# Four-tile A and eight-tile doubling in a hybrid attention and RWKV-7 layer, with some chunk work at other places of the order

## The edit

A and the doubling handle even and odd chunks at the same time. Odd chunks have the two heads of a pair on swapped halves of the partitions (rows_of), and units are stored in another order (place_of). The matmuls of A now alternate between four tiles of 64 by 64 of the PE array in place of two; Y1 and U1 between eight tiles of 32 by 32 in place of four; U2 and Y2 between four in place of two; T1, which computed a product for each of the two blocks before, computes the one that is used, on four tiles. T1 and Y2 have one bank each for all units. The scatter of the inverted blocks becomes 24 transfers in place of 16, u_inv first, each with its own semaphore. In ORDER the doubling jobs are whole, and gram, R, SA and St of some chunks stand at other places.

```diff
@@ -93,21 +93,21 @@
     ("w", "ga", 1),
     ("w", "ga", 2), ("vT", 0), ("rks",),
     ("w", "ga", 3), ("on", "dve", "lo", 19), ("on", "dve act", "take", "ga"),
-    ("w", "aq", 0), ("t_out",), ("on", "dve", "lo", 20), ("bonus", 0), ("bonus", 1), ("scatter", 0),
-    ("w", "aq", 1), ("gram", 0), ("scatter", 1),
-    ("w", "aq", 2), ("on", "dve", "lo", 22), ("scatter", 2),
-    ("w", "aq", 3), ("rot", "aq", 0), ("rot", "aq", 1), ("scatter", 3),
+    ("w", "aq", 0), ("t_out",), ("on", "dve", "lo", 20), ("bonus", 0), ("bonus", 1), ("scatter", 0, 0), ("scatter", 0, 1),
+    ("w", "aq", 1), ("gram", 0), ("scatter", 1, 0),
+    ("w", "aq", 2), ("on", "dve", "lo", 22), ("scatter", 1, 1), ("scatter", 1, 2),
+    ("w", "aq", 3), ("rot", "aq", 0), ("rot", "aq", 1), ("scatter", 1, 3),
     ("w", "ak", 0),
-    ("w", "ak", 1), ("Y1", 0), ("Y1", 1),
-    ("w", "ak", 2), ("T1", 0), ("U1", 0), ("qT", 0), ("qT", 1),
-    ("w", "ak", 3), ("T1", 1), ("U1", 1), ("rot", "ak", 0), ("Y2", 0),
-    ("w", "av", 0), ("U2", 0), ("R", 0), ("rot", "ak", 1),
-    ("w", "av", 1), ("SA", 0), ("vT", 1), ("bT", 1), ("Y2", 1), ("kT", 0), ("kT", 1), ("S", 0), ("gram", 1),
-    ("w", "av", 2), ("norm", 0), ("norm", 1), ("St", 0), ("Yc", 0), ("U2", 1),
-    ("w", "av", 3), ("take", "av"), ("PT", 0), ("PT", 1), ("S", 1), ("norm", 2), ("norm", 3), ("R", 1),
-    ("w", "gb", 0), ("vT", 2), ("bT", 2), ("SA", 1), ("gram", 2), ("PV", 0), ("PT", 2), ("PT", 3), ("St", 1), ("S", 2), ("Yc", 1),
+    ("w", "ak", 1), ("Y1",), ("qT", 0),
+    ("w", "ak", 2), ("on", "pe", "T1"), ("qT", 1), ("U1",), ("on", "dve", "T1"),
+    ("w", "ak", 3), ("rot", "ak", 0), ("Y2",),
+    ("w", "av", 0), ("U2",), ("R", 0), ("rot", "ak", 1),
+    ("w", "av", 1), ("SA", 0), ("vT", 1), ("bT", 1), ("gram", 1), ("kT", 0), ("kT", 1), ("S", 0),
+    ("w", "av", 2), ("norm", 0), ("norm", 1), ("St", 0), ("Yc", 0),
+    ("w", "av", 3), ("take", "av"), ("R", 1), ("PT", 0), ("PT", 1), ("S", 1), ("norm", 2), ("norm", 3),
+    ("w", "gb", 0), ("SA", 1), ("vT", 2), ("bT", 2), ("gram", 2), ("PV", 0), ("PT", 2), ("PT", 3), ("St", 1), ("S", 2), ("Yc", 1),
     ("w", "gb", 1), ("R", 2), ("norm", 4), ("norm", 5), ("PV", 1), ("vT", 3),
-    ("w", "gb", 2), ("SA", 2), ("PT", 4), ("PT", 5), ("gram", 3), ("St", 2), ("S", 3), ("PV", 2), ("Yc", 2), ("norm", 6), ("norm", 7),
+    ("w", "gb", 2), ("SA", 2), ("PT", 4), ("PT", 5), ("gram", 3), ("S", 3), ("St", 2), ("PV", 2), ("Yc", 2), ("norm", 6), ("norm", 7),
     ("w", "gb", 3), ("R", 3), ("take", "gb"), ("PT", 6), ("PT", 7), ("SA", 3), ("var", 0), ("rstd", 0),
...
@@ -163,6 +163,9 @@
             elif item[0] in ("gram", "SA", "S"):
                 for par in range(2):
                     put((item[0], 2 * item[1] + par), "aux")
+            elif item[0] in ("Y1", "U1", "U2"):
+                for odd in range(2):
+                    put((item[0], odd), "aux")
             else:
                 put(item, "aux")
...
+        def rows_of(c, par):
+            at = 64 * (par ^ c % 2)
+            return slice(at, at + 64)
+
+        def place_of(c):
+            return c % 2 * TT + c // 2
+
...
@@ -492,13 +503,21 @@
                 elif item[0] == "scatter":
                     sp.wait_ge(tu_zero, 2)
                     sp.wait_ge(s_t_out, 16)
-                    for dst, src in ((t_inv, 0), (u_inv, 1)):
-                        for par in range(2):
-                            for b in (item[1],):
-                                u0, row, col = (par * 4 + b) * UNITS, 64 * par + BASE * b, BASE * (b if src else b % 2)
-                                sp.dma_start(dst[row:row + BASE, :, col:col + BASE],
-                                             t_scratch[u0:u0 + UNITS, src, :].rearrange("u (i j) -> i u j", i=BASE)
-                                             ).then_inc(s_scatter, 16)
+                    for par in range(2):
+                        if item[1] == 0:
+                            for b in (2 * item[2], 2 * item[2] + 1):
+                                u0, row, col = (par * 4 + b) * UNITS, 64 * par + BASE * b, BASE * b
+                                sp.dma_start(u_inv[row:row + BASE, :, col:col + BASE],
+                                             t_scratch[u0:u0 + UNITS, 1, :].rearrange("u (i j) -> i u j", i=BASE)
+                                             ).then_inc(s_scatter_u, 16)
+                        else:
+                            b = item[2]
+                            for odd in range(2):
+                                u0, row, col = (par * 4 + b) * UNITS, 64 * par + BASE * (b ^ 2 * odd), BASE * (b % 2)
+                                us = slice(8 * odd, 8 * odd + 8)
+                                sp.dma_start(t_inv[row:row + BASE, us, col:col + BASE],
+                                             t_scratch[u0 + us.start:u0 + us.stop, 0, :].rearrange("u (i j) -> i u j", i=BASE)
+                                             ).then_inc(s_scatter_t, 16)
...
@@ -686,15 +705,18 @@
                     copy_out(item, prT[:, a[0] % 2, :], lambda b: b[:, 0:3 * P])
                 elif kind == "PV":
                     act.wait_ge(ya_done, a[0] + 1)
+                    taken(act, "U2", 0)
                     taken(act, "U2", 1)
                     A(y_hi[:, a[0], :], banks[PLACE[item][0]][:, 0:SEQ], ACT.Copy).then_inc(ya_hi, 1)
                 elif kind in ("Y1", "Y2"):
                     act.wait_ge(s_const, 16)
                     if kind == "Y2":
-                        copy_out(item, y_sb[:, 8 * a[0]:8 * a[0] + 8, 2 * BASE:C], filled32)
+                        copy_out(item, y_sb[:, :, 2 * BASE:C], lambda b: b[:, :].rearrange("p (u c) -> p u c", c=2 * BASE))
                     else:
                         act.wait_ge(y_zero, 1)
-                        copy_out(item, y_sb[:, 8 * a[0]:8 * a[0] + 8, BASE:2 * BASE], filled16, scale=cn("row_mask")[:, 0:1])
+                        for odd in range(2):
+                            copy_out(("Y1", odd), y_sb[:, 8 * odd:8 * odd + 8, BASE:2 * BASE], filled16,
+                                     scale=cn("row_mask")[:, 0:1])
...
@@ -914,7 +936,7 @@
                     for cc in range(2):
                         for par in range(2):
                             src = bank[64 * cc:64 * cc + 64, 0:TT * P].rearrange("p (t a s) -> p t a s", a=PAIRS, s=32)
-                            dst = nrm[64 * par:64 * par + 64, :].rearrange("p (t b a) -> p t b a", t=TT, b=2)
+                            dst = nrm[rows_of(cc, par), :].rearrange("p (b t a) -> p t b a", t=TT, b=2)
                             ins = V.tensor_scalar(dst[:, :, cc, :], src[:, :, :, par], 1e-24, -1.0, ALU.max, ALU.mult)
                     empty(ins, item)
                     taken(dve, "nT")
@@ -922,7 +944,7 @@
                 elif kind == "R":
                     c = a[0]
                     bank = full_bank(dve, item)
-                    d = d_neg[:, c * PAIRS:(c + 1) * PAIRS].unsqueeze(2).to_broadcast([P, PAIRS, C])
+                    d = d_neg[:, place_of(c) * PAIRS:(place_of(c) + 1) * PAIRS].unsqueeze(2).to_broadcast([P, PAIRS, C])
                     empty(V.tensor_tensor(r_neg[:, :, :], pairs_v(bank), d, ALU.mult), item)
...
@@ -1013,27 +1035,31 @@
                     dve.wait_ge(ya_hi, p + 1)
                     empty(V.tensor_tensor(y_lo[:, p, :], y, y_hi[:, p, :].bitcast(f32), ALU.subtract), item)
                 elif kind in ("T1", "U1", "U2"):
-                    half = a[0]
                     if kind == "T1":
 
-                        b, turn = PLACE[("U1", half)]
-                        dve.wait_ge(filled[b], turn + 1)
-                    bank = full_bank(dve, item)
-                    us = slice(8 * half, 8 * half + 8)
-                    if kind == "T1":
-                        d = t_inv[:, us, 0:BASE]
-                        ins = V.tensor_tensor(d, filled16(bank), d, ALU.add)
-                    elif kind == "U1":
+                        taken(dve, "U1", 0)
+                        taken(dve, "U1", 1)
+                        bank = full_bank(dve, item)
+                        for odd in range(2):
+                            for par in range(2):
+                                r = rows32(par, odd)
+                                d = t_inv[r, 8 * odd:8 * odd + 8, 0:BASE]
+                                product = bank[r, 8 * odd * BASE:8 * (odd + 1) * BASE].rearrange("p (u c) -> p u c", c=BASE)
+                                ins = V.tensor_tensor(d, product, d, ALU.add)
+                        empty(ins, item)
+                        return
+                    for odd in range(2):
+                        bank, us = full_bank(dve, (kind, odd)), slice(8 * odd, 8 * odd + 8)
                         for par in range(2):
-                            for b in range(2):
-                                r = rows32(par, b)
-                                d = u_inv[r, us, 2 * BASE * b + BASE:2 * BASE * b + 2 * BASE]
```

(172 more changed lines are left out.)

## The computation

```python
def reference(x, norm_gain, w_in, ...):
    u = rms_norm(x, norm_gain)                     # x: 256 tokens x 1024
    p = u @ w_in                                   # q, k, v, gate of A; r, k, v, w, a, gate of B
    y_a = moba_attention(rotary(q), rotary(k), v)  # 8 heads of 64, causal over 256 tokens
    y_a = y_a * silu(gate_a)
    y_b = rwkv7_time_mix(...) * silu(gate_b)       # 8 heads of 64
    h = x + concatenate([y_a, y_b]) @ w_out
    return rms_norm(h, final_gain)

def step(state, inp):                              # the scan inside rwkv7_time_mix
    r_t, w_t, k_t, v_t, kk_t, a_t = inp
    sa = einsum('bhvk,bhk->bhv', state, -kk_t)
    state = (state * w_t[:, :, None, :]
             + sa[..., None] * (kk_t * a_t)[:, :, None, :]
             + v_t[..., None] * k_t[:, :, None, :])
    return state, einsum('bhvk,bhk->bhv', state, r_t)
```

## The kernel as it stood

| | us |
|---|---|
| median of 3 runs | 186.18 (185.66 to 186.57) |
| the profiled execution | 185.7 |
| its span | 183.6 |

### One profiled run, no edit

How to read it: one execution, slowest core, us unless ns; L and a number is a source line. 1 busy time by engine, 2 the same in 40 slices (tenths; PEclk the granted TensorE clock), 3 DMA queues, 4 the chain that set the end, 5 groups by cost and what they waited for, 6 DMA issues and landing times.

```text
span 183.6 us, 4845 instructions
## 1 busy us (share of the span) xinstructions
PE 173.6 (95%) x1972; PEld 151.0 (82%) x1972; DVE 119.8 (65%) x294; ACT 94.0 (51%) x182; POOL 88.0 (48%) x52
## 2 busy tenths in 40 slices
PE   7899999999999998999998999998999999999980
PEld 6789999899999886888886878796888797888870
DVE  0797758958323899990226859477546869865681
ACT  4794999743427750224635057562624378261342
POOL 4047548999765833036997304522055053654000
PEclk9999999999999999999999999999999999999998
DMA  6999734677278523799565700523003403530033
GB/s 218 305 342 367 265 130 132 200 224 278 48 129 325 187 104 75 193 178 300 171 223 195 226 14 2 138 94 118 2 11 109 118 0 114 187 161 0 4 114 114
DMA packets 14742, 28.08 MB, mean 153 GB/s; under 512 B 7552, under 2 KB 7936, under 8 KB 14720
## 3 DMA queue, kind: packets, MB, share of 16 engines
q1 hardware_dynamic: 14576, 27.57, 47.6%
q10 hardware_dynamic: 144, 0.20, 0.3%
HBM read 25.93 MB, written 1.84 MB: 151 GB/s over the span
## 4 chain that ended last, share of the span: by engine, by line
PE 61%; DVE 10%; DMA 9%; ACT 7%; issue 5%; POOL 3%; SPq 2%; ACTq 0%; DVEq 0%
PE bank L1166 13%; PE bank L1168 12%; PE bank L1167 12%; DMA a_scratch<-kk 4%; DMA w_raw<-in_ga 3%; POOL w_lo L530 3%; PE bank L1387 2%; DMA xt<-in_x 2%; DVE blk L833 2%; ACT w_hi L562 2%; PE bank L1430 2%; SPq L485 2%; DVE blk L836 2%; PE bank L1482 1%; PE bank L1406 1%
## 5 line engine op out<-in xcount | busy, mean ns | idle before, releaser
L530 POOL TENSOR_TENSOR w_lo<-w_raw,w_hi 128x1024 fp32r<-128x1024 f32 x34 | 81.9, 2422 | 71.1 <-ACT w_hi L562 71.1
L562 ACT ACTIVATE w_hi<-w_raw 128x1024 fp32r<-128x1024 f32 x39 | 41.1, 1060 | 32.8 <-DMA w_raw<-in_ak 14.0
L1166 PE MATMUL bank<-u_hi,w_hi 128*128 128x256 f32 x144 | 41.5, 288 | 0.0
L1167 PE MATMUL bank<-u_hi,w_lo 128*128 128x256 f32 x144 | 40.7, 283 | 0.0
L1168 PE MATMUL bank<-u_lo,w_hi 128*128 128x256 f32 x144 | 40.7, 283 | 0.0
L1166 PEld LDWEIGHTS bank<-u_hi,w_hi 128*128 128x128 f32 x144 | 27.6, 191 | 1.1 <-POOL w_lo L530 0.4
L1167 PEld LDWEIGHTS bank<-u_hi,w_lo 128*128 128x128 f32 x144 | 27.6, 192 | 0.0
L1168 PEld LDWEIGHTS bank<-u_lo,w_hi 128*128 128x128 f32 x144 | 27.6, 192 | 0.0
L1166 PE MATMUL bank<-w_hi,u_hi 128*128 128x512 f32 x48 | 19.5, 406 | 0.0
L1167 PE MATMUL bank<-w_hi,u_lo 128*128 128x512 f32 x48 | 18.7, 391 | 0.0
L1168 PE MATMUL bank<-w_lo,u_hi 128*128 128x512 f32 x48 | 18.7, 390 | 0.0
(11 more groups left out here) (217 smaller groups left out, 315.0 us busy)
## 6 DMA issues: line engine op xcount, KB each, us to landing
w_raw<-in_wo SPq DMA_DIRECT2D x8, 512.0 KB, 3.6
w_raw<-in_k SPq DMA_DIRECT2D x4, 512.0 KB, 6.2
w_raw<-in_r SPq DMA_DIRECT2D x4, 512.0 KB, 5.1
w_raw<-in_v SPq DMA_DIRECT2D x4, 512.0 KB, 4.4
w_raw<-in_ga SPq DMA_DIRECT2D x4, 512.0 KB, 6.3
w_raw<-in_aq SPq DMA_DIRECT2D x4, 512.0 KB, 7.9
w_raw<-in_ak SPq DMA_DIRECT2D x4, 512.0 KB, 4.9
w_raw<-in_av SPq DMA_DIRECT2D x4, 512.0 KB, 5.7
```

Source lines behind the costliest of these rows:

```text
L530: nc.gpsimd.tensor_tensor(w_lo[n % SLOTS][:, :, :], w_raw[n % RAW_SLOTS][:, :, :], w_hi[n % SLOTS][:, :, :].bitcast(f32), ALU.subtract).th ...
L562: A(w_hi[n % SLOTS][:, :, :], w_raw[n % RAW_SLOTS][:, :, :], ACT.Copy).then_inc(hi_done, 1)
L1166: mm(out, a_hi, b_hi, start=first, stop=False, skip_group_check=True)
L1167: mm(out, a_lo, b_hi, start=False, stop=False, skip_group_check=True)
```

## Timing with the edit

The kernel now needs 2.9% more time.

The changed kernel takes 191.23 us (median of 4 runs, 189.88 to 192.54) against 185.92 us before (median of 4 runs, 185.04 to 186.57): ratio 1.029, 95% interval 1.024 to 1.035. It is slower, by 5.3 us. The profiled execution took 189.88 us, the fastest of the four, so its trace shows 4.2 us of loss (a span of 187.8 us in place of 183.6), and the other 1.1 us is in no trace.

A forecast was written before the change was run, and what follows sets the result against it. TensorE, busy 173.6 of 183.6 us, was taken to bound the kernel. Gains of 2.6 us on the jobs and 0.2 on A, less 0.3 for VectorE and 0.3 for late loads, gave -2.2 us: 184.0 us, range 182.6 to 185.7.

The forecast's parts named there:

- TensorE time removed behind 69 us shortens the run: From the bonus matmuls at 68.95 us on, waits run almost wholly through TensorE, so time removed there counts: 2.6 us.
- a wait of 0.62 us inside U2: Placed ahead of U2; it mostly goes, as a whole piece lies between Y2 and U2: 0.4 us gained.
- The late scatter: Eight more scatter issues delay the third and fourth ak loads; the fourth may come 3.6 us later, costing 0.3 us.
- The growth of the waits near 125 us: VectorE has more small operations, so waits near 125 us grow: 0.3 us back.
- The terms of the jobs: Gains from doubling jobs: T1 0.6 us, Y2 about 0.5, U2 about 0.4, Y1 and U1 0.35 each.
- T1 lost 64 matmul instructions: In the doubling, T1 loses half its matmuls: 0.6 us less for certain.
- Two tiles to four: Y2 and U2 go from two tiles to four: about 0.5 and 0.4 us less.
- Four tiles to eight: Y1 and U1 go from four tiles to eight: 0.35 us less each, with issue and shared columns holding back part.
- a fixed one per step on a tile: Each job of eight units takes about 0.61 us whatever its tiles, so twice the tiles should shorten the jobs.
- The matrices A: A, 2.08 us long, may halve, but lies ahead of 69 us: 0.2 us counts.
- The strongest way to the other side: Tiles sharing columns do not overlap; late ak weights and longer scatter stall TensorE 2 us or more: about 187.2 us.
- Slower: The outcome that the changed kernel takes longer than the kernel before, given a chance of 0.10.

## Looking back

### Why the prediction was wrong

**The outcome.** Forecast were 184.0 us and a gain of 2.2 us; the kernel takes 191.2 us, 5.3 us more than before. The main cause is a gap of 2.91 us inside the job U1 (small matmuls of the doubling), in which TensorE had no instructions: they come by DMA in blocks of 256, and the changed order puts the small jobs T1, qT and U1, 392 instructions of TensorE, directly behind each other. With half of U1's products left out, which shortens the dense run by 128 of its instructions, the gap was gone and the kernel took 186.5 us, for products that take 0.6 us. That is 4.7 us less, of which the traces show 3.6. With everything computed but the dense jobs a piece of projection apart (and ScalarE's copies of Y1 ahead of its conversions of weights), U1 ran without a gap, TensorE kept its full clock, and the kernel took 187.0 us, against 190.0 us with those copies early and the dense run kept.

**The step that failed: "TensorE time removed behind 69 us shortens the run".** The prediction took TensorE's matmul time behind 69 us for the whole chain and booked 2.6 us of it as gain. The sum counted matmul time and asked only for data: banks, copies, weights. It did not ask whether the instructions would be there. A matmul instruction of 32 by 32 with 16 columns takes about 9.5 ns of TensorE (128 in 1.2 us) and is two instructions with its weight load; a projection piece has 24 instructions for 2.9 us.

Four things show that the gap is the supply of instructions. Counted along TensorE's own stream (matmuls, weight loads, semaphore operations), it begins behind 1986 instructions; the gaps of the other runs begin behind 1729 or 1730, 1986 and 2241, steps of 256 to within one, whatever job stands there. A packet of the instruction queue (16 packets of 0.26 MB in all in the kernel before, so 16 KB each, one for each 256 instructions) lands 1.3 to 1.5 us before the end of every one of them; here it landed at 95.91 us and the gap ended at 97.30. The gap stays whether eight tiles or four take turns (2.91 and 3.29 us). And the kernel before, with nothing changed but Y1 computed twice, got such a gap of 1.82 us inside the doubled Y1.

From one gap's end to the next it took 5.7 us (90.40 to 96.12 us in the run with the copies early), while dense jobs use a block up in 1.2 us. Over all gaps, the time from the beginning of one block to that of the next was 3.1 to 5.9 us, so there is no single figure for it. That the next block is asked for when the one before it is begun is what these times suggest; no run changed the way it is fetched, and why the packet that ends the gap started 2.6 us after its block's predecessor had begun (94.97 and 92.34 us) stays open. The mean load of the DMA does not tell it: 0.65 from 90 to 98 us, and 0.66 before. The start of the packet itself lies in the gap, as the DMA view of the changed kernel from 94.6 to 95 us has it:

```profile
q8 instruction: 1, 0.02, 14.6%
```

The Trainium skill, in "Runtime: NRT & Kernel Launch", section "Instruction fetch mechanics", says that instructions are refilled in blocks of 16 KiB, which are 256, and that the next is fetched while the present one runs. The trace agrees on the size, with 256 or 257 counted between two gaps. The page calls the cost of crossing a block "mostly hidden"; here it was 2.91 us, and the measurement decides.

The warning stood in the profile of the kernel before: a wait of 0.62 us inside U2, behind its first matmul, that was put down to "issue". It lies behind 2241 instructions, on the same grid, and ends at 99.92 us, 1.4 us after a packet landed. The prediction placed it ahead of U2, read it as a late copy and booked its end as a gain of 0.4 us.

**The clock took its share.** The mean granted clock was 0.72 from 90 to 98 us and 0.86 from 98 to 106: TensorE ran at 1.2 in place of 2.4 GHz from 93.5 to 100.3 us. It fell 1.7 us after the end of the wait of 1.90 us ahead of T1 and 0.9 us before the gap in U1 began, so the gap was not what it fell after. With half of U1 left out and no gap in it, but a wait of 1.80 us ahead of T1, it fell as well, from 92.9 to 96.3 us. The projection piece behind U1 took 4.2 us (97.5 to 101.7) in place of 2.9, and 4.4 us in that run. The account from the start of Y1 to that of SA 0, the first solve behind the doubling: 4.8 us of gaps, less the 0.6 us that stood there before, plus 1.3 us of half clock, less 0.1 us of shorter jobs, is 5.4 us; the stretch took 24.4 us in place of 18.9.

**The late scatter: right mechanism, wrong place and size.** The prediction had eight more scatter issues delay the ak weights and cost 0.3 us. The fourth ak load was issued 3.9 us later (81.11 against 77.23 us), as forecast, and the first av load 3.8 us later (83.47 against 79.66), but no projection waited for weights. ScalarE did, and behind it in its order stood the copies of Y1, so T1 started 1.90 us late. With the copies alone moved ahead the kernel took 190.0 us, 1.2 us less, and that may be nothing, as a run that changed only U1's order and kept both stops took 190.1: most of the time came back as gaps at the ends of blocks (0.46 and 3.83 us). With U1 halved the copies brought 1.7 us (186.5 to 184.9). The growth of the waits near 125 us, booked at 0.3 us, did not come: TensorE's waits behind 110 us sum to 1.3 us in either kernel.

**The terms of the jobs.** T1 lost 64 matmul instructions, 0.6 us at 9.5 ns each, as forecast. Two tiles to four was worth what was said and a little more: half of Y2 took 0.69 us before and all of it 0.75 now, the same for U2. Four tiles to eight was worth nothing, where 0.35 us each was counted for Y1 and U1: Y1 took 1.31 us before and 1.26 now, U1 1.37 us with four tiles in turn and 1.33 with eight (122 instructions each). So the tiles do not set the time of those; a rate of instructions, one small matmul and its load in 9.5 ns, would explain it, and no run shows that by itself. The kernel before allowed this reading, with 128 instructions in 1.25 us on four tiles; the prediction took the time for a fixed one per step on a tile.

**The matrices A: right in the halving.** They took 1.16 in place of 2.08 us, and nothing of it, where 0.2 us was counted, reached the end: the bonus matmuls began at 69.73 us, before at 69.58. In the run with the jobs apart the bonus matmuls waited 0.77 us for VectorE there.

**The strongest way to the other side** was named as tiles in shared columns that do not overlap, with late weights: 187.2 us. Tiles in shared columns did overlap where two became four, and the weights of the projections came in time. Slower was one of the outcomes given; its reason was not among them.

### What to carry to other kernels

When small matmuls are made to run more densely, count instructions as well as time: here TensorE got 256 instructions (128 small matmuls with their loads) every 3.1 to 5.9 us where it stopped, used them up in as little as 1.2 us, and stood still for the rest, whatever the tiles. Long matmuls between the dense jobs took the gap in U1 away. An idle time put down to "issue" in the middle of a job, where the kernel has no wait, is the sign to look for before packing more behind it. And an engine that works in order carries a delay to whoever stands behind: look at what each in-order engine does just ahead of a copy that TensorE needs.

### What the runs showed of the hardware

- Matmuls of 32 by 32 with 16 columns went at about 9.5 ns each on four and on eight tiles (128 in 1.24 and 1.19 us to the start of the next job), those with 32 columns at 19 ns on two tiles (32 in 0.62 us) and 11 ns on four (64 in 0.68 us). Matmuls of 64 by 64 with 64 columns went from 31 ns on two tiles to 17 ns on four (64 in 2.01 and 1.09 us to the start of the next job).
- TensorE's instructions came in packets of 16 KB, one for each 256 of them. In eight gaps of seven kernels, 0.46 to 3.83 us long, TensorE went on 1.3 to 1.5 us after the packet had landed.
- The granted clock fell after a gap of 1.32 us (in the run with the copies early and U1 halved), after waits of 1.80, 1.90 and 1.97 us for the copies of Y1, and inside gaps of 3.83 and 1.82 us. It stayed at full speed in the run whose longest stops between 82 and 114 us were 0.93, 0.84 and 0.81 us.
